# Delta rule inverses: substitution on 16x16 blocks, and one more TensorE level above it

### What does this kernel compute?

```python
# CHUNK = 64, HEADS = 4, head size 128; k_beta = k * beta, g = cumsum of log decay in the chunk
L = where(strict, einsum('bhnid,bhnjd->bhnij', k_beta, k) * decay, 0)
t_inv = triangular_solve(eye + L, eye, left_side=True, lower=True, unit_diagonal=True)
u = t_inv @ v_beta
w = t_inv @ (k_beta * exp(g))
...
def step(S, inp):                       # over the chunks, in order
    v_new = u_c - w_c @ S
    o_c = qd_c @ S + a_c @ v_new
    S = S * exp(gl_c) + kd_c^T @ v_new
...
x = x + (sigmoid(gate_a) * y_a + sigmoid(gate_b) * y_b) @ w_out
```

### What was edited?

The substitution works on 16x16 blocks, the two diagonal ones of each 32x32 block side by side in one partition, so 14 steps instead of 30, of two operations each. A new level 4 on TensorE joins 16 to 32: a product of the off-diagonal block with the left inverse, a ScalarE copy with a row mask, two further products, and VectorE adds them in. Both groups' substitution now comes before the first state update. The products of the last two passes, which lay inside the first group's substitution, are moved behind it. Level 6 works over all 128 rows where it used 64. GpSimd zeroes two more tiles and makes the mask.

```diff
-    STEPS = BLK - 2
+    SUB = BLK // 2
+    STEPS = SUB - 2
     CHUNKS = range(TT)
     EARLY = PER * Q
-    AT_ONCE = 9
-    SHARE = -(-(STEPS - AT_ONCE) // EARLY)
...
-        term = sb("term", [P, BLK * BLK // 4])
+        term = sb("term", [P, 2 * SUB * SUB // 4])
+        T4 = sb("T4", [P, GK, BLK])
+        quad_rows, low_rows = sb("quad_rows", [P, P // BLK]), sb("low_rows", [P, 1])
...
+        tiles16 = lambda ap: ap[:, 0:PK * SUB].rearrange("p (k t) -> p k t", t=SUB)
+        blocks16 = lambda ap: ap[:, :, :].rearrange("p i j -> p (i j)").rearrange("p (u r) -> p u r", u=2)[:, :, 0:SUB * BLK].rearrange("p u (i j) -> p u i j", j=BLK)[:, :, :, 0:SUB]
...
+            nc.gpsimd.memset(T[:, :, :], 0.0).then_inc(s_blank, 1)
+            nc.gpsimd.memset(T4[:, :, :], 0.0).then_inc(s_blank, 1)
+            nc.gpsimd.memset(quad_rows[:, :], -1.0).then_inc(s_low, 1)
+            pool.wait_ge(s_low, 1)
+
+            nc.gpsimd.affine_select(out=quad_rows[:, :], in_=quad_rows[:, :], compare_op=ALU.is_ge, fill=0.0, base=-SUB,
+                                    pattern=[[-BLK, P // BLK]], channel_multiplier=1).then_inc(s_low, 1)
+            pool.wait_ge(s_low, 2)
+            nc.gpsimd.affine_select(out=quad_rows[:, :], in_=quad_rows[:, :], compare_op=ALU.is_ge, fill=0.0, base=BLK - 1,
+                                    pattern=[[BLK, P // BLK]], channel_multiplier=-1).then_inc(s_low, 1)
...
+            def level4_first(n):
+                if n == 0:
+                    act.wait_ge(s_blank, 2)
+                    act.wait_ge(s_low, 4)
+                act.wait_ge(s_t4, n + 1)
+                copy(T4[:, span(n), 0:SUB], tiles16(psB[n % PER]), low_rows[:, 0:1]).then_inc(s_t4c, 1)
...
-                nc.vector.transpose(A[:, :, :], rows_in[:, :, :].rearrange("p k i -> p i k")).then_inc(s_in, 1)
+                nc.vector.transpose(A[:, 0:BLK, :], rows_in[:, :, :].rearrange("p k i -> p i k")).then_inc(s_in, 1)
                 dve.wait_ge(s_in, g + 1)
-                nc.vector.tensor_scalar(T[:, :, :], A[:, :, :], -1.0, None, ALU.mult).then_inc(s_sub, 1)
+                dve.wait_ge(s_blank, 1)
+                nc.vector.tensor_scalar(blocks16(T), blocks16(A), -1.0, None, ALU.mult).then_inc(s_sub, 1)
...
-                shape = [P, BLK - 1 - j, j]
-                part = term[:, 0:shape[1] * j].rearrange("p (i c) -> p i c", c=j)
+                shape = [P, 2, SUB - 1 - j, j]
+                part = term[:, 0:2 * shape[2] * j].rearrange("p (u i c) -> p u i c", u=2, c=j)
+                a, t = blocks16(A), blocks16(T)
                 dve.wait_ge(s_fwd, before)
-                nc.vector.tensor_tensor(part, A[:, j + 1:BLK, j:j + 1].to_broadcast(shape), T[:, j:j + 1, 0:j].to_broadcast(shape), ALU.mult).then_inc(s_fwd, 1)
+                nc.vector.tensor_tensor(part, a[:, :, j + 1:SUB, j:j + 1].to_broadcast(shape), t[:, :, j:j + 1, 0:j].to_broadcast(shape), ALU.mult).then_inc(s_fwd, 1)
                 dve.wait_ge(s_fwd, before + 1)
-                nc.vector.tensor_tensor(T[:, j + 1:BLK, 0:j], T[:, j + 1:BLK, 0:j], part, ALU.subtract).then_inc(s_fwd, 1)
+                nc.vector.tensor_tensor(t[:, :, j + 1:SUB, 0:j], t[:, :, j + 1:SUB, 0:j], part, ALU.subtract).then_inc(s_fwd, 1)
...
-                nc.vector.transpose(Xc[:, :, :].rearrange("p k j -> p j k"), T[:, :, :].rearrange("p i j -> p j i")).then_inc(s_out, 1)
-                nc.vector.transpose(Yc[:, :, :].rearrange("p k i -> p i k"), T[:, :, :]).then_inc(s_out, 1)
-                dve.wait_ge(s_out, 2 * (g + 1))
+                nc.vector.transpose(Xc[:, :, :].rearrange("p k j -> p j k"), T[:, 0:BLK, :].rearrange("p i j -> p j i")).then_inc(s_out, 1)
+                nc.vector.transpose(Yc[:, :, :].rearrange("p k i -> p i k"), T[:, 0:BLK, :]).then_inc(s_out, 1)
+
+            def level4(n):
+                dve.wait_ge(s_y4, n + 1)
+                x, y = Xc[:, span(n), 0:SUB], Yc[:, span(n), SUB:BLK]
+                nc.vector.tensor_tensor(x, x, tiles16(psA[2 * (n % PER)]), ALU.add).then_inc(s_y4c, 1)
+                nc.vector.tensor_tensor(y, y, tiles16(psA[2 * (n % PER) + 1]), ALU.add).then_inc(s_y4c, 1)
+
+            def place(g):
+                for n in range(g * PER, (g + 1) * PER):
+                    level4(n)
+                dve.wait_ge(s_y4c, 2 * PER * (g + 1))
...
+            dve.wait_ge(s_low, 3)
+            nc.vector.tensor_reduce(low_rows[:, :], quad_rows[:, :], AX_X, ALU.add).then_inc(s_low, 1)
             for j in range(1, STEPS + 1):
                 substitute(0, j)
-                if j == 10:
-                    products(2)
-                if j == 20:
-                    products(3)
+            products(2)
             blocks_out(0)
+            products(3)
             dve.wait_ge(s_neg, 1)
             dve.wait_ge(s_state, 1)
+            place(0)
             blocks_in(1)
-            for j in range(1, AT_ONCE + 1):
+            for j in range(1, STEPS + 1):
                 substitute(1, j)
-            j = AT_ONCE + 1
+            blocks_out(1)
             for t in range(EARLY):
                 residual(t)
-                for _ in range(SHARE):
-                    if j <= STEPS:
-                        substitute(1, j)
-                        j += 1
                 state(t)
-            blocks_out(1)
+            place(1)
             for t in range(EARLY, TT):
...
+            def level4_first(n):
+                g, k0 = group(n), n % PER * PK
+                pe.wait_ge(s_out, 2 * g + 1)
+                if g == 0:
+                    pe.wait_ge(s_lt, upto(LAST - 1))
+                for m in range(PK):
+                    for b in range(P // BLK):
+                        last = nc.tensor.matmul(tiles16(psB[n % PER])[quad(b), m, :], LT[g][quad(b), k0 + m, quad(b)], Xc[quad(b), k0 + m, 0:SUB], start=True, stop=True)
+                last.then_inc(s_t4, 1)
+
+            def level4(n):
+                g, k0 = group(n), n % PER * PK
+                x, y = tiles16(psA[2 * (n % PER)]), tiles16(psA[2 * (n % PER) + 1])
+                pe.wait_ge(s_out, 2 * g + 2)
+                if g == 0:
+                    pe.wait_ge(s_lt, upto(LAST))
+                pe.wait_ge(s_t4c, n + 1)
+                for m in range(PK):
+                    for b in range(P // BLK):
+                        nc.tensor.matmul(x[quad(b), m, :], Yc[quad(b), k0 + m, :], T4[quad(b), k0 + m, 0:SUB], start=True, stop=True)
+                    for b in range(P // BLK):
+                        last = nc.tensor.matmul(y[quad(b), m, :], T4[quad(b), k0 + m, :], Yc[quad(b), k0 + m, SUB:BLK], start=True, stop=True)
+                last.then_inc(s_y4, 1)
...
-                    last = nc.tensor.matmul(a[j + 2 * m // PK][highest, c], LT[g][lowest, k0 + m, highest], X[lowest, k0 + m, :], start=True, stop=True)
+                    last = nc.tensor.matmul(a[j + 2 * m // PK][:, c], LT[g][:, k0 + m, :], X[:, k0 + m, :], start=True, stop=True)
...
-                    last = nc.tensor.matmul(b[j + 2 * m // PK][lowest, c], T6[highest, n % PER, f], Y[g][highest, k0 + m, highest], start=True, stop=True)
+                    last = nc.tensor.matmul(b[j + 2 * m // PK][lowest, c], T6[:, n % PER, f], Y[g][:, k0 + m, highest], start=True, stop=True)
...
-                for step in (level5_first, level5, level6_first, level6):
+                for step in (level4_first, level4, level5_first, level5, level6_first, level6):
```

More of the change, by code:

```diff
@@ L623, in phase_chan_proj @@
         s_tanh, s_row, s_st, s_str = sem("tanh_ready"), sem("gate_ready"), k.s_stored.convs, k.s_stored.rows
+        k.chan_spent = range(s_m.num, s_row.num + 1)
         block = ctx.enter_context(nc.Block())
@@ L938, in phase_delta @@
         s_place = sem("blocks_placed")
+        s_blank, s_low = sem("solve_tiles_zeroed"), sem("row_mask")
+        s_t4, s_t4c, s_y4, s_y4c = sem("level4_first"), sem("level4_first_copied"), sem("level4"), sem("level4_added")
         s_t5, s_t5c, s_y5, s_y5c = sem("level5_first"), sem("level5_first_copied"), sem("level5"), sem("level5_copied")
@@ L971, in load_v @@
                     sp.dma_start(V[:, n % PER, i], a_s[HEADS + i, n * NB:(n + 1) * NB, :].rearrange("(q p) d -> p q d", p=P)).then_inc(s_v[n], 16)
+            sp.sem_clear(k.chan_spent)
             stored = k.s_stored
@@ L1082, in levels @@
             def levels(g):
-                for step in (level5_first, level5, level6_first, level6):
+                for step in (level4_first, level5_first, level5, level6_first, level6):
                     for n in range(g * PER, (g + 1) * PER):
@@ L1260, in level5_first @@
                 if n % PER == 0:
-                    pe.wait_ge(s_out, 2 * g + 1)
+                    pe.wait_ge(s_y4c, 2 * PER * (g + 1))
                 for m in range(PK):
@@ L1271, in level5 @@
                 pe.wait_ge(s_t5c, n + 1)
-                if n % PER == 0:
-                    pe.wait_ge(s_out, 2 * g + 2)
                 for m in range(PK):
@@ L1380, in tiles @@
```

(2 more changed lines are left out.)

### What did one profiled run look like?

The page is one execution under the profiler, slowest core; times in us unless marked ns, Lnnn a source line. Parts: engine busy times, 40 slices in busy tenths (PEclk is TensorE's granted clock), DMA queues, the critical chain, the costliest instruction groups (busy, mean ns, idle before and its releaser), DMA issues. The chain is left out here.

```text
span 892.3 us, 14203 instructions; the slowest of 8 cores (880.9 to 892.3 us)
## 1 busy us (share of the span) xinstructions
PE 789.6 (88%) x5546; PEld 700.1 (78%) x5546; DVE 517.6 (58%) x1067; ACT 354.5 (40%) x773; POOL 163.2 (18%) x163
## 2 busy tenths in 40 slices
PE   4899999999689999999999989748879779986598
PEld 3899988888568888888888878748779747776596
DVE  3545534334436777554545452996935668996681
ACT  4646432223223343333323345433333456663440
POOL 1000003722201111100000026301000124344320
PEclk9999999999979999999999999956957888998699
DMA  7634433332442336445444359002117969330351
GB/s 193 222 107 123 81 82 96 95 95 74 111 100 59 92 80 145 128 106 138 126 106 127 95 142 234 8 3 48 48 50 147 229 142 275 76 102 7 116 167 48
DMA packets 132706, 98.64 MB, mean 111 GB/s; under 512 B 14240, under 2 KB 120736, under 8 KB 132512
## 3 DMA queue, kind: packets, MB, share of 16 engines
q1 hardware_dynamic: 132640, 97.74, 42.3%
HBM read 70.98 MB, written 26.74 MB: 110 GB/s over the span
## 5 line engine op out<-in xcount | busy, mean ns | idle before, releaser
L58 PE MATMUL ap_ps<-ap_w_hi,h_hi 128*128 128x260 f32 (+1 forms) x400 | 133.0, 333 | 7.1 <-DVE ap_w_lo L425 5.6
L60 PE MATMUL ap_ps<-ap_w_hi,h_lo 128*128 128x260 f32 (+1 forms) x400 | 130.1, 325 | 0.0
L59 PE MATMUL ap_ps<-ap_w_lo,h_hi 128*128 128x260 f32 (+1 forms) x400 | 129.6, 324 | 0.0
L764 DVE SCALAR_TENSOR_TENSOR cp_acc<-cp_ps,taps,cp_acc 128x512 f32<-128x512 f32 (+2 forms) x96 | 72.0, 750 | 71.9 <-ACT cp_acc L700 69.7
L58 PE MATMUL cp_ps<-h_hi,cp_kv_hi 128*128 128x512 f32 x256 | 102.1, 399 | 5.3 <-DVE cp_kv_lo L753 5.3
L59 PE MATMUL cp_ps<-h_lo,cp_kv_hi 128*128 128x512 f32 x256 | 100.9, 394 | 0.0
L60 PE MATMUL cp_ps<-h_hi,cp_kv_lo 128*128 128x512 f32 x256 | 100.8, 394 | 0.0
L58 PEld LDWEIGHTS ap_ps<-ap_w_hi,h_hi 128*128 128x128 f32 x400 | 76.0, 190 | 14.0 <-DVE ap_w_lo L425 6.4
L60 PEld LDWEIGHTS ap_ps<-ap_w_hi,h_lo 128*128 128x128 f32 x400 | 75.9, 190 | 6.4
L59 PEld LDWEIGHTS ap_ps<-ap_w_lo,h_hi 128*128 128x128 f32 x400 | 76.0, 190 | 5.9
L58 PE MATMUL cp_ps_own<-h_hi,cp_own_hi 128*128 128x256 f32 (+1 forms) x224 | 65.5, 292 | 3.4 <-DVE cp_own_lo L753 3.4
(11 more groups left out here) (263 smaller groups left out, 1798.4 us busy)
## 6 DMA issues: line engine op xcount, KB each, us to landing
w_stage<-in_w_in SPq DMA_DIRECT2D x48, 512.0 KB, 5.4
ap_x_ring<-in_x SPq DMA_DIRECT2D x16, 512.0 KB, 4.6
k_s<-ap_x_ring SPq DMA_DIRECT2D x32, 256.0 KB, 2.8
a_s<-cp_out_t SPq DMA_DIRECT2D x32, 256.0 KB, 3.3
early_keys<-k_s SPq DMA_DIRECT2D x12, 512.0 KB, 22.7
v_s<-ap_v_out SPq DMA_DIRECT2D x16, 256.0 KB, 2.8
dl_K<-a_s SPq DMA_DIRECT2D x16, 256.0 KB, 5.9
dl_V<-a_s SPq DMA_DIRECT2D x16, 256.0 KB, 5.3
```

The lines of the kernel that those rows point to most:

```text
L58: nc.tensor.matmul(out, w_hi, x_hi, start=first, stop=False)
L59: nc.tensor.matmul(out, w_hi, x_lo, start=False, stop=False)
L60: return nc.tensor.matmul(out, w_lo, x_hi, start=False, stop=last)
L764: nc.vector.scalar_tensor_tensor(part, bank(turn, back, start), taps[:, tap_tile(turn), TAPS - 1 - back:TAPS - back], part, ALU.mult, ALU. ...
```

### What were the times without the change?

| | |
|---|---|
| time, median of 3 | 896.38 us (892.47 to 930.99) |
| profiled execution, its own time | 894.09 us |
| its span, slowest core | 892.3 us |
| busy in the span: TensorE, VectorE, ScalarE, GpSimd | 88%, 58%, 40%, 18% |
| mean granted TensorE clock of that core | 0.929 |
| stretch 530 to 591 us: TensorE and VectorE busy, clock | 40.79 us, 40.05 us, 0.88 |
| 591 to 614 us | 22.02 us, 14.24 us, 0.50 |
| 614 to 641 us | 21.36 us, 25.63 us, 0.88 |
| 641 to 675 us | 27.65 us, 14.04 us, 0.65 |
| 675 to 700 us | 25.00 us, 16.14 us, 0.93 |

### What was expected?

The delta stage was taken as one dependent chain over VectorE, ScalarE copies and TensorE, so its losses are the kernel's. Terms -3 - 10.5 + 7 - 6 sum to -12.5 us, giving 884 us, range 871 to 899.

### Did it help?

The kernel now needs 2.8% more time.

The changed kernel is slower: the ratio of its time to the kernel before is 1.028 (95% interval 1.025 to 1.030), measured side by side; its median is 916.8 us. The medians of before are lifted by disturbed executions, so ratios are used here. The profiled execution took 917.87 us (span 916.3 us) against 894.09 us (892.3 us).

What follows compares the result with a forecast made beforehand.

Steps and rivals of the forecast that it cites:

- State updates, -10.5 us: First eight state rounds of the delta stage: 34.6 us before, about 24 without the 21 substitution steps between them, so -10.5 us.
- The substitution itself, 8 us per group: VectorE's substitution: 28 operations of at most 112 elements replace 60, taking about 8 us instead of 23.
- Level 4, 5 to 10 us per group: New TensorE level: 768 records per group at a quarter to half of 26.5 ns each, 5 to 10 us.
- The second group's share, forecast at +7 us: Second group's new level lies bare, at 6 to 11 us, less the 2 us transpose that moves ahead: +7 us.
- the first group's start of level 5, forecast at -3: First group: the old first TensorE level starts near 588 instead of 591, so -3 us.
- Levels 5 and 6, -3 us per group through the clock: 128 rows wake the clock partway, though the first product loads 128 weight columns; with faster first state rounds, -6 us in all.
- The way to slower, about 915 us: Four-strip products run singly at clock 0.50: new levels 20 us per group, wide product 7 more; slower by over 2%: 0.07.

### Why was the prediction wrong?

The main cause of the slowdown is the number of TensorE instructions in the new level 4. It adds 768 small products, 3072 instructions, and they ran at 256 per 3.3 to 3.7 us. Level 4 cost 39 us on the path (the stage takes 169.2 us with it and 130.1 us without), while the rest of the change saved 16 us (130.1 against 146.1 us before), the wide level 6 and its 7 us among it. Three measurements point to the supply of instructions. TensorE ran 128 product records with 128 weight loads, then stood still for 1.4 to 1.9 us with no wait, over and over, and one 16 KB packet of the instruction queue came per burst. With eight times the columns in every product, twice the array's time for each (27 ns a record where it was 13), the idle time fell from 17.4 to 0.6 us and the kernel's time moved by 0.2%. With half the instructions, as each product read its f32 operands as bf16 and was one record and one load, the ratio to before fell from 1.028 to 1.004.

Point by point, with the predicted 884 us (12.5 us less) against a measured 2.8% more:

- **State updates, -10.5 us: right.** The eight updates went from 34.6 to 23.9 us, since no substitution lay between them.
- **The substitution itself, 8 us per group: nearly right.** It took 9.6 us in the first group and 7.7 us in the second. Operations of 112 elements took 0.27 to 0.28 us; a few ran at 0.6 to 0.8 us.
- **Level 4, 5 to 10 us per group: the step that failed.** It took the pace of two row strips, 26.5 ns per record, and scaled it down for four strips and half the columns. The array did keep that promise inside a burst, at its dear end: 13 ns a record, half of 26.5, would be 10 us per group. Here is TensorE's timeline of the changed kernel at clock 0.50, eight records in each row:

```profile
581.65 0.30 PE L1309 MATMUL dl_psA<-dl_T,dl_Yc 32*32 32x16 f32 x8 [2.06 <-ACT dl_T L1053]
581.75 0.31 PE L1311 MATMUL dl_psA<-dl_Yc,dl_T 32*32 32x16 f32 x8
581.86 0.31 PE L1309 MATMUL dl_psA<-dl_T,dl_Yc 32*32 32x16 f32 x8
```

  Eight records start per 0.105 us, 13 ns each. Over the level the pace was 27.5 ns (the second group's two later products, 512 records from 654.6 to 668.7 us), because of the idle time between the bursts. The second group's share, forecast at +7 us, was +19.8; the first group's start of level 5, forecast at -3, was +4.7.
- **Levels 5 and 6, -3 us per group through the clock: wrong in sign.** They took 6.0 and 4.6 us longer, and gave back 1.3 us in the later updates. The forecast had 128 rows wake the clock: it was 0.50 up to the second product of level 6 and 1.00 from 621 us in the first group and from 696 us in the second, while on 64 rows it was 0.50 to the end of level 6. With level 6 alone put back on 64 rows the stage was 6.9 us shorter.
- **The way to slower, about 915 us: the right size by the wrong mechanism.** It had the small products running one at a time at clock 0.50, 20 us per group, and the wide level 6 adding 7. The sizes came out so, but products on four strips did share time (records 13 ns apart), and the time was lost in idle time between the bursts. That the number came near 915 was luck.

Two things are left open. The first time that TensorE stood still in the second group lasted 4.0 us instead of about 1.5, while loads of values kept the DMA engines at a share of 0.93 (649.4 to 651.6 us). The instruction packet behind that wait started only at 651.0 us, as the loads ran out, and then took no longer than the others (1.0 us); whether the loads held it back wasn't tested. And 17 of the 39 us were idle time in the changed kernel, the rest mostly products that ran. No run shortened the array's work alone, so what a faster array would save isn't measured; with one pass per product, where a burst took 1.2 instead of 1.9 us, the next one began no earlier (3.6 us behind it), which speaks for very little.

### What carries over to other kernels?

Price many small TensorE products by their instructions, not only by their columns. In this kernel each f32 product of level 4 was two records and two weight loads, and behind the first 149 to 155 records of the level the bursts of 256 such instructions began 3.3 to 3.7 us apart where TensorE waited for no other engine; with one pass, where a burst took 1.2 instead of 1.9 us, it was still 3.6 us (657.8 and 661.4 us). The finer blocking here took 32 of 60 VectorE operations out of each group's substitution and put in 384 such products, so the break-even must be counted in instructions on the path. No run tried one product over 128 rows in place of four over 32. An estimate from the paces seen: at 256 per 3.3 to 3.7 us the sixteen instructions of four small products take 0.21 to 0.23 us, and two records with 128 columns of weights took 0.43 us at clock 0.50 in level 6 (216 ns each), so fewer instructions alone would not be a gain there. The wider matmul that was to hold up the clock was paid at the low clock first: 216 ns a record at 0.50 instead of 107.

### What did the runs show of the hardware that was not expected?

- In level 4 of the changed kernel TensorE ran in bursts of 256 instructions (128 records, 128 weight loads), which began 3.3 to 3.7 us apart, with one 16 KB packet of the instruction queue per burst. A burst took about 2 us; then the engine stood idle for 1.4 to 2.1 us, once for 4.0, and the profile gives no cause but "issue".
- After the pause ahead of level 4 TensorE ran 155 records in the first group (574.3 to 575.7 us) and 149 in the second (647.7 to 649.0 us) before the first hole.
- Twice the granted clock and four times the columns left level 4's pace as it was: 0.50 and 16 columns in the changed kernel, 1.00 and 64 columns in the stretches shown, at ratios of 1.028 and 1.028.
- Moving 128 columns instead of 16 in each of 768 products cost 0.2% of the kernel's time, within the intervals; level 4 itself grew by 3.8 of its 39 us.
- With TensorE busy throughout, the granted clock stayed at 0.50 through level 6's first product over 128 rows (604 to 618 us; 64 columns moved for 128 loaded) and rose to 1.00 in the middle of the second (64 for 64; 0.76 in the mean of 619 to 623 us).
